# Experts of a routed layer: from one expert per tile with weights stationary to four experts packed into three tiles of 128 rows

## The diff under test

Four experts form a group, and their 4 x 96 rows fill three tiles of 128: tile 0 holds expert 0 and 32 rows of expert 1, tile 1 holds 64 rows each of experts 1 and 2, tile 2 holds 32 rows of expert 2 and all of expert 3. There are 24 tiles in place of 32. In gate and up the turned tokens are now stationary and the weights stream, 512 columns at a time. Each expert's rows in a tile are one or two matmuls whose stationary operand fills 64 or 32 of TensorE's 128 columns (`PIECES`: first column, columns, slot), issued one after another for each block k of the contraction. The result now lies with the tokens on the partitions, so it is turned by two more transposes and copied once more by VectorE before the down product, which is in pieces as well. TensorE's order stays gate and up of t, transposes of t + 1, and then transposes of the activations of t, down of t. There is one buffer for the down result, not two. Gate/up and down weights have semaphores of their own: the first is loaded anew when gate and up are done, the second when down is done; slots 2 and 3 both wait for the last tile of the group. (Removed lines that the kernel above shows are left out of the diff.) GpSimd passes the table's columns straight to its gathers and scatters; before, it copied each to a fixed place first.

```diff
-    NW = 4
-    w_loaded, gathered, scattered = ([sem(f"moe_{n}{b}") for b in range(NW)] for n in ("w_loaded", "gathered", "scattered"))
-    names = "ent_loaded more_loaded turned hT_act hT_dve made_gu silu acted made_y y_dve y_act zero go placed0 placed1"
-    q = {n: sem(f"moe_{n}") for n in names.split()}
+    NW, NG, TILES = 4, NE // 4, NE * R // P
+    PIECES = (((0, 64, 0), (64, 32, 0), (96, 32, 1)), ((0, 64, 1), (64, 64, 2)), ((0, 32, 2), (32, 32, 3), (64, 64, 3)))
+    gathered, scattered = ([sem(f"moe_{n}{b}") for b in range(NW)] for n in ("gathered", "scattered"))
+    gu_loaded, wd_loaded = ([sem(f"moe_{n}{b}") for b in range(NW)] for n in ("gu_loaded", "wd_loaded"))
+    ent_loaded, zero, turned, hT_act, hT_dve = (sem(f"moe_{n}") for n in ("ent_loaded", "zero", "turned", "hT_act", "hT_dve"))
+    made_gu, silu, acted, a_turned, aT_ready = (sem(f"moe_{n}") for n in ("made_gu", "silu", "acted", "a_turned", "aT_ready"))
+    made_y, y_act, y_dve = sem("moe_made_y"), sem("moe_y_act"), sem("moe_y_dve")
+    more = {n: sem(f"more_{n}") for n in ("ent gathered loaded turned hT_act hT_dve made_gu silu acted a_turned aT_ready "
+                                          "made_y y_act y_dve scattered go").split()}
     with memory(e) as (sb, ps), nc.Block() as block:
...
-        hx = e.late[0:R, NL * 6 * D:NL * 6 * D + NW * D].rearrange("p (u n) -> p u n", u=NW)
-        y = e.obT[:].rearrange("p h n -> p (h n)")[0:R, 0:NW * D].rearrange("p (u n) -> p u n", u=NW)
-        hT = e.beside_x1[:, 0:2 * KD * R].rearrange("p (d k n) -> p d k n", d=2, k=KD)
-        act_g, aT = (e.beside_x1[:, (2 * KD + 4 * x) * R:(2 * KD + 4 * x + 4) * R].rearrange("p (d k n) -> p d k n", d=2, k=2)
-                     for x in range(2))
-        hp = ps("moe_hp", [P, 2, 512])
+        ent, more_ent = sb("moe_ent", [P, TILES, 4], I32), sb("moe_more_ent", [R, 4], I32)
+        hx = e.late[:, NL * 6 * D:NL * 6 * D + NW * D].rearrange("p (u n) -> p u n", u=NW)
+        y = e.obT[:].rearrange("p h n -> p (h n)")[:, 0:NW * D].rearrange("p (u n) -> p u n", u=NW)
+        hT = e.beside_x1[:, 0:2 * D].rearrange("p (d k n) -> p d k n", d=2, k=KD)
+        act_g, act = (e.beside_x1[:, 2 * D + x * 2 * DE:2 * D + (x + 1) * 2 * DE].rearrange("p (d n) -> p d n", d=2)
+                      for x in range(2))
+        aT = sb("moe_aT", [P, 2, 2, P])
+        hp, yp = ps("moe_hp", [P, 2, 512]), ps("moe_yp", [P, 2, 512])
         gu = [ps(f"moe_gu{b}", [P, 512]) for b in range(2)]
-        yp = [ps(f"moe_yp{b}", [R, 2, 512]) for b in range(2)]
-        gut = [g[:, 0:4 * R].rearrange("p (t n) -> p t n", t=4) for g in gu]
-        hpt = hp[:, :, 0:KD // 2 * R].rearrange("p c (k n) -> p c k n", n=R)
+        ap = ps("moe_ap", [P, 512])
...
-        def load_weights(sp, u, ex):
-            sp.dma_start(wgu[u], a["we_gu"][ds(ex, 1)].squeeze(0)).then_inc(w_loaded[u], 16)
-            sp.dma_start(wd[u], a["we_down"][ds(ex, 1)].squeeze(0)).then_inc(w_loaded[u], 16)
...
+        def load_gate_up(sp, u, ex):
+            sp.dma_start(wgu[u], a["we_gu"][ex]).then_inc(gu_loaded[u], 16)
+        def load_down(sp, u, ex):
+            sp.dma_start(wd[u], a["we_down"][ex]).then_inc(wd_loaded[u], 16)
...
+        def turn_tokens(pe, src, n, done):
             for k in range(KD):
...
+                mm = pe.transpose(hp[:, k // half, k % half * P:k % half * P + n], src[0:n, k * P:(k + 1) * P], e.c("ident")[0:n, 0:n])
+            mm.then_inc(done, 1)
+        def gate_up(pe, d, pieces, k):
+            for at, n, u in pieces:
+                mm = pe.matmul(gu[d][at:at + n, :], hT[:, d, k, at:at + n], wgu[u][:, k, :], start=(k == 0), stop=(k == KD - 1))
+            return mm
+        def turn_act(pe, d, n, done):
+            for k in range(2):
+                mm = pe.transpose(ap[:, k * P:k * P + n], act[0:n, d, k * P:(k + 1) * P], e.c("ident")[0:n, 0:n])
+            mm.then_inc(done, 1)
+        def down(pe, d, pieces, done):
             for c in range(2):
                 for k in range(2):
...
+                    for at, n, u in pieces:
+                        mm = pe.matmul(yp[at:at + n, c], aT[:, d, k, at:at + n], wd[u][:, k, c * 512:(c + 1) * 512],
+                                       start=(k == 0), stop=(k == 1))
+            mm.then_inc(done, 1)
...
+            for i, at, n, x, first in ((0, 0, R, 0, 0), (0, 96, 32, 1, 0), (1, 0, 64, 1, 32), (1, 64, 64, 2, 0), (2, 0, 32, 2, 64),
+                                       (2, 32, R, 3, 0)):
+                sp.dma_start(by_group[at:at + n, :, i, :], table[first:first + n, x]).then_inc(ent_loaded, 16)
...
+                load_gate_up(sp, u, u)
+            for u in range(EARLY, NW):
+                load_down(sp, u, u)
+            for g in range(1, NG):
+                t = 3 * (g - 1)
+                for u in range(2):
+                    sp.wait_ge(made_gu, t + u + 1)
+                    load_gate_up(sp, u, 4 * g + u)
+                    sp.wait_ge(made_y, t + u + 1)
+                    load_down(sp, u, 4 * g + u)
+                sp.wait_ge(made_gu, t + 3)
+                for u in range(2, 4):
+                    load_gate_up(sp, u, 4 * g + u)
+                sp.wait_ge(made_y, t + 3)
+                for u in range(2, 4):
+                    load_down(sp, u, 4 * g + u)
...
+            for t in range(NW):
+                gather(pool, hx[:, t], ent[:, t, 0:1], gathered[t])
+            for t in range(TILES):
+                if t + NW < TILES:
+                    pool.wait_ge(turned, t + 1)
+                    gather(pool, hx[:, t % NW], ent[:, t + NW, 0:1], gathered[t % NW])
+                pool.wait_ge(y_act, t + 1)
+                pool.wait_ge(y_dve, t + 1)
+                scatter(pool, y[:, t % NW], ent[:, t, 1:2], scattered[t % NW])
             for u in range(NW):
...
+                pool.wait_ge(scattered[u], 16 * (TILES // NW))
...
-            pe_turn(pe, 0, 0, 0)
-            def first(n, i, u, d):
-                pe_gate_up(pe, n, i, u, d)
-                if not isinstance(n, int) or n + 1 < NE:
-                    pe_turn(pe, n + 1, i + (u + 1) // NW, (u + 1) % NW)
-                pe_down(pe, n, u, d)
-            first_round(pe, first)
...
+            def turn(t):
+                pe.wait_ge(gathered[t % NW], 16 * (t // NW + 1))
+                after(pe, hT_act, t)
+                after(pe, hT_dve, t)
+                turn_tokens(pe, hx[:, t % NW], P, turned)
+            def products(t, ks):
+                for k in ks:
+                    if k == 0:
+                        pe.wait_ge(hT_act, t + 1)
+                        pe.wait_ge(hT_dve, t + 1)
+                        after(pe, acted, t - 1)
+                        for u in sorted({u for _, _, u in PIECES[t % 3]}):
+                            after(pe, gu_loaded[u], 16 * (t // 3 + (u >= EARLY)))
+                    mm = gate_up(pe, t % 2, PIECES[t % 3], k)
+                    if k == KD - 1:
+                        mm.then_inc(made_gu, 1)
+            def turned_act(t):
+                pe.wait_ge(acted, t + 1)
+                after(pe, aT_ready, t)
+                turn_act(pe, t % 2, P, a_turned)
+            def result(t):
+                pe.wait_ge(aT_ready, t + 1)
+                after(pe, y_act, t)
+                after(pe, y_dve, t)
+                for u in sorted({u for _, _, u in PIECES[t % 3]}):
+                    after(pe, wd_loaded[u], 16 * (t // 3 + (u >= EARLY)))
+                down(pe, t % 2, PIECES[t % 3], made_y)
+            turn(0)
+            for t in range(TILES):
+                products(t, range(KD))
+                if t + 1 < TILES:
+                    turn(t + 1)
+                turned_act(t)
+                result(t)
...
+            low(0)
+            for t in range(TILES):
+                act_e.wait_ge(made_gu, t + 1)
+                after(act_e, acted, t - 1)
+                act_e.activation(act_g[:, t % 2], gu[t % 2][:, 0:DE], ACT.Silu).then_inc(silu, 1)
+                if t + 1 < TILES:
+                    low(t + 1)
+                out(t)
...
+            def keep_turned(t):
+                dve.wait_ge(a_turned, t + 1)
+                after(dve, made_y, t - 1)
+                dve.tensor_copy(aT[:, t % 2], ap[:, 0:2 * P].rearrange("p (k n) -> p k n", k=2)).then_inc(aT_ready, 1)
...
+            high(0)
+            for t in range(TILES):
+                dve.wait_ge(silu, t + 1)
+                after(dve, a_turned, t - 1)
+                dve.tensor_tensor(act[:, t % 2], act_g[:, t % 2], gu[t % 2][:, DE:2 * DE], ALU.mult).then_inc(acted, 1)
+                if t + 1 < TILES:
+                    high(t + 1)
+                keep_turned(t)
+                out(t)
```

More of the change, by code:

```diff
@@ L2102, in stage_moe @@
         wd = [e.wd_early[:, u] for u in range(EARLY)] + [wd_late[:, u] for u in range(NL)]
-        ent = sb("moe_ent", [R, NE, 4], I32)
-        more_ent, place = sb("moe_more_ent", [R, 4], I32), sb("moe_place", [R, NW, 2], I32)
```

(195 more changed lines are left out.)

## The computation

```python
D_MODEL, N_EXPERTS, D_EXPERT = 1024, 32, 256
def run_block(args):
    tok_b, w_b, e = args
    xb = h_pad[tok_b]                     # rows of tokens routed to expert e
    yb = (jax.nn.silu(xb @ we_gate[e]) * (xb @ we_up[e])) @ we_down[e]
    return yb * w_b[:, None].astype(yb.dtype)
```

## Baseline

| | |
|---|---|
| time, median of 3 runs | 2082.69 us (2082.2 to 2083.85) |
| the profiled execution | 2081.27 us, span 2079.6 us |
| TensorE busy | 1837.3 us, 88% of the span |
| first gate and up matmul of the expert stage | at 1643.95 us |
| first load of the final stage | at 2031.95 us |
| HBM read and written | 254.44 MB and 43.90 MB |

### Its profile

The page is one execution under the profiler, slowest core; times in us unless marked ns, Lnnn a source line. Parts: engine busy times, 40 slices in busy tenths (PEclk is TensorE's granted clock), DMA queues, the critical chain, the costliest instruction groups (busy, mean ns, idle before and its releaser), DMA issues. The chain is left out here.

```text
span 2079.6 us, 36716 instructions
## 1 busy us (share of the span) xinstructions
PE 1837.3 (88%) x15442; PEld 1251.6 (60%) x15442; DVE 757.4 (36%) x1549; ACT 408.3 (20%) x877; POOL 245.5 (12%) x296
## 2 busy tenths in 40 slices
PE   6999789979999699999999996986996499999980
PEld 4654455558888476666666663434553377777760
DVE  4101656514655433333333322893234011111116
ACT  3010444502333011111111111110101011111112
POOL 2000656500000000000000000000001312112110
PEclk9999999989999799999999997995998699999995
DMA  5502999841110110111101107313300588888826
GB/s 186 210 1 92 327 318 354 300 163 31 30 32 19 36 42 27 42 33 46 36 33 46 37 19 243 124 61 136 126 31 31 171 324 312 324 306 327 310 79 260
DMA packets 86626, 292.62 MB, mean 141 GB/s; under 512 B 18488, under 2 KB 28344, under 8 KB 75952
## 3 DMA queue, kind: packets, MB, share of 16 engines
q1 hardware_dynamic: 65632, 228.72, 30.7%
q0 software_dynamic: 19536, 56.49, 7.7%
q10 hardware_dynamic: 1312, 5.31, 0.8%
HBM read 254.44 MB, written 43.90 MB: 143 GB/s over the span
## 5 line engine op out<-in xcount | busy, mean ns | idle before, releaser
L1287 PE MATMUL gate_p<-rows,gate_w 128*128 128x352 f32 x768 | 284.8, 490 | 0.7 <-DMA gate_w<-in_w_in 0.7
L1041 PE MATMUL rw_pp<-rows,rw_w 128*128 128x264 f32 x896 | 205.9, 391 | 9.3 <-DMA rows<-xn_rows 9.3
L1041 PEld LDWEIGHTS rw_pp<-rows,rw_w 128*128 128x128 f32 x896 | 171.1, 192 | 42.4 <-issue 11.3
L1287 PEld LDWEIGHTS gate_p<-rows,gate_w 128*128 128x128 f32 x768 | 129.9, 190 | 54.6 <-issue 3.8
L1879 PE MATMUL x_p<-late 128*128 128x512 f32 (+1 forms) x288 | 129.9, 606 | 1.5 <-PEq L1602 1.5
L2170 PEld LDWEIGHTS moe_gu<-rows,wgu 128*128 128x128 f32 x1024 | 119.9, 196 | 9.0 <-issue 7.6
L2170 PEld LDWEIGHTS moe_gu<-rows,late 128*128 128x128 f32 x1024 | 116.9, 192 | 8.1 <-issue 8.1
L2170 PE MATMUL moe_gu<-rows,wgu 128*128 128x96 f32 x1024 | 119.7, 279 | 1.1 <-ACT rows L2193 1.1
L2170 PE MATMUL moe_gu<-rows,late 128*128 128x96 f32 x1024 | 116.5, 275 | 0.0
L1656 POOL MEMSET empty<- 128x1056 int32 x1 | 1.0, 977 | 842.8 <-POOLq L1198 842.8
L1513 DVE TENSOR_TENSOR tl<-tl,scan_zb 128x256 f32<-128x256 f32 x64 | 27.0, 421 | 195.7 <-PE scan_zb L1301 195.7
(11 more groups left out here) (382 smaller groups left out, 2980.2 us busy)
## 6 DMA issues: line engine op xcount, KB each, us to landing
wgu<-in_we_gu SPq DMA_DIRECT2D x16, 2048.0 KB, 8.5
late<-in_we_gu SPq DMA_DIRECT2D x16, 2048.0 KB, 8.3
wd<-in_we_down SPq DMA_DIRECT2D x16, 1024.0 KB, 12.2
late<-in_we_down SPq DMA_DIRECT2D x16, 1024.0 KB, 12.0
rows<-in_cache_v SPq DMA_DIRECT2D x44, 256.0 KB, 4.4
gate_rows<-u_rw SPq DMA_DIRECT2D x60, 176.0 KB, 1.8
rows<-in_cache_kT SPq DMA_DIRECT2D x34, 256.0 KB, 4.6
mix_gate<-gate_rows SPq DMA_DIRECT2D x16, 528.0 KB
```

The source lines that it names most:

```text
L1041: mm = pe.matmul(pp[u % 2][:, c, 0:QN], w[:, n % 2, k, :], e.xnT[:, k, at:at + QN], start=(k == 0), stop=(k == KD - 1))
L1287: mm = pe.matmul(out[:, 0:GATE_N], gw[:, j % 2, k, :], e.xnT[:, k, at], start=(k == 0), stop=(k == KD - 1))
```

## Measured

Change in run time: +6.8%.

The kernel after takes 2224.77 us (median of 4 runs, 2222.38 to 2224.97) against 2082.44 us before: 1.0682 times as long, 95% interval 1.0668 to 1.0696. The prediction was 2035 us.

A forecast was written before the change was run, and what follows sets the result against it. The stage turns from TensorE-bound to DMA-bound: 112 MB take 325 us from about 1630 us, with a slower start and a last tile to finish. Last down at 1970, 50 us earlier, less a little for table loads: 2035 us, between 2018 and 2060.

The forecast's parts named there:

- the one from four equal pieces to unequal ones: Expert-stage tiles: pieces run side by side as in the sample attention, so gate and up take 6.9 us, down 3.5.
- its way to the slow side: Mixed tiles (64, 32, 32): unequal pieces don't overlap fully, three rounds for two, about 2105 us; chance of slower 0.07.
- TensorE's sum with full overlap: Expert stage on TensorE alone: 13 us a tile, 39 a group, 312 against 376, which would give 63 us.
- The wait ahead of the down product: Each tile's bare wait for silu, product, turn and VectorE's copy before down: about 1.2 us.
- the transfers: Expert-stage weights and rows: 345 GB/s at a nearly full share, 43 us a group, 112 MB in 325 us.
- a little: At the start, six small table loads give back a little of the 50 us gain; no size given.

## Looking back

### Why the prediction was wrong

**The cause of the slowdown is that matmuls into pieces of 64 and of 32 columns do not run side by side on TensorE.** Two of the three tiles of each group mix them, and the stage from its first gate and up to its last down took 513.9 us in place of 375.7. With only the 64-wide piece of those tiles cut into two of 32, and the same products and weight stream, the kernel took 2017.25 us in place of 2224.77, and 3.2% less than the kernel before. Gate and up of such a tile fell from 15.95 to 7.07 us and down from 8.01 to 3.64. Over 16 tiles the two differences, 13.25 us in sum, make 212 us; the whole kernel became 207.5 us faster, the same within some 2%.

**The larger part is lost overlap, the smaller part the change of width itself.** The stream alternated 64, 32, 32, 64, ... and changed width 15 times in the gate and up and 7 times in the down of a mixed tile. With the pieces sorted by width, one change in each, gate and up fell to 14.07 us and down to 7.20, which is 0.13 us for each change that was gone. The kernel took 2186.78 us, 38 us less and not 16 x 20 x 0.13 = 43, because the sorted order also lost an overlap between equal pieces of neighbouring tiles. The other 169.5 us of the 207.5 are mainly the two widths running one after the other, 0.86 us more in each of a mixed tile's 12 steps (12 x 16 x 0.86 = 165 us). It is the width and not the number of pieces: with one 32-wide piece left out of nearly every mixed tile the kernel still took 2223.13 us, while tiles of four 32-wide pieces or two 64-wide ones ran with all pieces at once, 7.0 to 7.1 us for gate and up.

The Trainium skill states a rule that fits, in "TensorEngine Tiling (Array Packing)", section Key Properties: "Changing tiling mode (not just tile) drains the TensorE", while different tiles can run matmuls in parallel. The same page lists 128x64 and 128x32 as separate configurations under Available Configurations. The traces here agree: gate and up take 15.95 us for a tile that mixes the two widths, 7.07 for one that doesn't.

**The step that failed** was the one from four equal pieces to unequal ones. The prediction read from the sample attention, an earlier stage, that 16 passes of 512 columns into 32-wide pieces took 1.92 us, four at a time, and gave every tile 6.9 us for gate and up and 3.5 for down. That row holds only pieces of one width. It carries over to the tile of 64 and 64 (7.0 us) and, in the experiment, to four of 32, but not to 64 beside 32. The prediction named this as its way to the slow side, with a chance of 0.07 and 2105 us. Even that was too low: it put a mixed tile at three rounds in place of two, so that gate, up and down would cost about what they cost before. Per step the mixed tiles take the time of four passes, not of two, and the changes of width on top: 15.95 us for gate and up, where three passes would give 8 x 3 x 0.43 = 10.3.

**What was right: TensorE's sum with full overlap.** The prediction had 13 us a tile, 39 us a group and 312 us from the first gate and up to the last down. With one width per tile the kernel needs 38.24 us a group and 308.5 us in all (1646.92 to 1955.43). The wait ahead of the down product was put at 1.2 us a tile and is 0.76, 18 us over the stage; the kernel before waited there only seven times, 2.7 us in all. It is the price of the new orientation, and with full overlap the shorter matmuls pay for it.

**What was mis-sized: the transfers.** The prediction said that the weight stream would bound the stage at 43 us a group, at 345 GB/s. That contradicted the row it was taken from: 325 GB/s at a share of 0.87 is 374 GB/s at a full share. With one width per tile the DMA engines moved 379 to 390 GB/s at a share of 0.95 to 0.98, and TensorE never waited for weights. In the changed kernel the question didn't arise, since the slower matmuls left the DMA engines at 0.55 to 0.69 in the full windows up to 2080 us. So the prediction was wrong in both directions: too fast by 190 us for the kernel with mixed widths, and 18 us too slow for one with the overlap it had assumed.

**The start.** The prediction gave back "a little" for the six small table loads. It is 4 to 5 us: the first large loads of the stage were issued 3.5 us after the first small one, where it had been 0.4 before, and the stage's first gate and up began 6 us later than before, of which 1.4 came from earlier stages.

### What to carry to other kernels

When matmuls are packed into parts of TensorE's columns, give all pieces that should overlap the same width, even if that means more instructions: here four pieces of 32 took less than half the time of 64, 32 and 32 (7.07 us and 15.95). If widths have to differ, sort the work so that the width changes rarely, look at which pieces meet at the seams between tiles, and count the time of each width in full, one after the other. A row of the profile that shows overlap speaks only for the mix of shapes it holds.

### What the runs showed of the hardware

- Two 64-wide pieces, or four 32-wide ones, each with 512 columns of 32-bit data from its own or a shared weights block, take a pass in 0.43 us together. A mixed tile needs the same for its 64-wide piece alone, and again for its 32-wide pieces.
- A 32-bit matmul's two passes on one piece don't hold up its neighbour: with two pieces of 64, their passes start within 0.01 us of each other, and the next pair 0.43 us later.
- Alternating widths cost about 0.13 us at each change, beyond the loss of overlap: 1.88 us for 14 changes in gate and up, 0.81 us for 6 in down.
- Equal pieces overlap across tiles too, the end of one tile's down with the start of the next tile's gate and up (two 64-wide pieces at 1907.53 us of the changed kernel).
- TensorE's busy share hid all of this: it was 38.5 of 40 us in a stage in which half of the columns had no piece running for much of the time, and 37.8 with one width per tile, where the mixed tiles' matmuls took less than half as long. Its busy time says that something runs, not how many pieces.
- The DMA engines moved up to 390 GB/s in a 40 us window of the expert stage, where 325 was the most in that stage's windows of before.
